# The first tiles of a decoder block, and the inputs of its router: the order of the work and what is normed first

### What does this kernel compute?

```python
def rms_norm(x, g):
    xf = x.astype(jnp.float32)
    y = xf * lax.rsqrt(jnp.mean(xf * xf, axis=-1, keepdims=True) + EPS)
    return (y * g.astype(jnp.float32)).astype(x.dtype)

# in reference():
    u = rms_norm(h, g_mix[i]) @ w_in[i]                  # 512x1024 @ 1024x1988
    ...                                                  # sparse attention beside a causal convolution
    h = h + jnp.concatenate([attn, conv], axis=-1) @ w_out[i]
    y = moe(rms_norm(h, g_ffn[i]).reshape(B * S, D), w_router[i], ...)   # 32 experts, top 4
    h = h + y.reshape(B, S, D)
    ...                                                  # gated per-layer embedding, final norm
# in moe():
    logits = (x @ w_router).astype(jnp.float32) + b_router.astype(jnp.float32)
    top_v, top_e = lax.top_k(logits, TOP_K)
    gates = jax.nn.softmax(top_v, axis=-1)
```

### What does the change do?

Three things. The first stage is ordered tile by tile: each tile is normed, transposed and split before the next, the first products with w_in start when the first tile is split, and the transposes of the fourth tile stand between the products of the second and the third. The router reads h itself instead of its normed rows: the gain g_ffn is multiplied into the router's weights (`wrg_done`, one new operation on VectorE, its gain loaded by one more small transfer), and the row's inverse root is multiplied onto the logits (`logits`). The transposes of h and the router's products are placed among the last products with w_out. The normed rows are still made and stored, for the experts.

```diff
--- before.py
+++ after.py
@@ -91,7 +91,7 @@
 
 
         cst = sb("cst", [P, NCONST])
-        par = sb("par", [P, 152])
+        par = sb("par", [P, 160])
         gbc = sb("gbc", [P, D])
         h = sb("h", [P, NT, D])
         with ExitStack() as s0:
@@ -121,7 +121,7 @@
             m8 = sb("m8", [P, 8], F32, s1)
             attn = sb("attn", [P, 512], F32, s1)
             stage = sb("stage", [P, 128], F32, s1)
-            stage2 = sb("stage2", [28, 128], F32, s1)
+            stage2 = sb("stage2", [36, 128], F32, s1)
             wr = sb("wr", [P, NK, NE], F32, s1)
             diag = sb("diag", [P, DIAGS, P], F32R, s1)
             tri_r = sb("tri_r", [P, 2 * P], F32R, s1)
@@ -252,6 +252,7 @@
         cr_done, crs_done, cz_done, csg_done, mix_done, mhi_done, mlo_done = (sem(n) for n in (
             "cr_done", "crs_done", "cz_done", "csg_done", "mix_done", "mhi_done", "mlo_done"))
         csum_done = sem("csum_done")
+        wrg_done = sem("wrg_done")
         h1_done, out_done = sem("h1_done"), sem("out_done")
         xn_out = sem("xn_out")
         rlog_done, rex_in, rex_out, sel_done, pos_done, gates_done = (sem(n) for n in (
@@ -592,7 +593,8 @@
                     act.wait_ge(sq_done, n)
                 junk = (rl[:, 0:2, :] if n < NT else lg[:, :, :]).rearrange("p a n -> p (a n)")
                 nc.scalar.activation(junk, h[:, n % NT, :], ACT.Square, accum_out=st[:, 0, n % NT:n % NT + 1]).then_inc(sq_done, 1)
-                root(n)
+                if n < NT:
+                    root(n)
 
             def root(n):
 
@@ -613,21 +615,28 @@
                    None if c < SPLIT1 else c - SPLIT1 + 1, 2 * ATT_W if c < 4 else 2048)
 
             act.dma_start(stage[0:TAPS * NJ, :], conv_dw_w[0].rearrange("k (j c) -> (k j) c", j=NJ)).then_inc(s_stage, 16)
-            for v, r0, r in ((conv_glu_b, 0, 8), (conv_dw_b, 8, 4), (conv_ln_g, 12, 4), (conv_ln_b, 16, 4), (g_ple, 20, 8)):
+            for v, r0, r in ((conv_glu_b, 0, 8), (conv_dw_b, 8, 4), (conv_ln_g, 12, 4), (conv_ln_b, 16, 4), (g_ple, 20, 8), (g_ffn, 28, 8)):
                 act.dma_start(stage2[r0:r0 + r, :], v[0].rearrange("(j c) -> j c", j=r)).then_inc(s_stage, 16)
-            for t in range(NT):
-                squares(t, s_x[t], 16)
+            def x_split(t):
+                for q in range(2):
+                    act.wait_ge(tp_done, 2 * t + q + 1)
+                    nc.scalar.activation(t_four(0, 4 * q, t), ps[:, t + 4 * q, :].rearrange("p (k c) -> p k c", k=4),
+                                         ACT.Copy).then_inc(thi_done, 1)
+
+            squares(0, s_x[0], 16)
+            squares(1, s_x[1], 16)
             act.wait_ge(par_tp, 1)
             nc.scalar.activation(par[:, 0:124], ps[:, 7, 0:124], ACT.Copy).then_inc(par_in, 1)
-            nc.scalar.activation(par[:, 124:152], ps[:, 7, 128:156], ACT.Copy).then_inc(par_in, 1)
+            nc.scalar.activation(par[:, 124:160], ps[:, 7, 128:164], ACT.Copy).then_inc(par_in, 1)
             act.wait_ge(par_in, 2)
             nc.scalar.activation(par_round, par[:, 0:TAPS * NJ], ACT.Copy).then_inc(parr_done, 1)
-            for n in range(2 * NT):
-                if n == 4:
-                    hi1(0)
-                act.wait_ge(tp_done, n + 1)
-                t, k0 = n // 2, 4 * (n % 2)
-                nc.scalar.activation(t_four(0, k0, t), ps[:, n, :].rearrange("p (k c) -> p k c", k=4), ACT.Copy).then_inc(thi_done, 1)
+            x_split(0)
+            squares(2, s_x[2], 16)
+            x_split(1)
+            hi1(0)
+            squares(3, s_x[3], 16)
+            x_split(2)
+            x_split(3)
             for c in range(1, 6):
                 hi1(c)
             act.wait_ge(rest_done, 1)
@@ -742,23 +751,21 @@
             nc.scalar.activation(bup[0:64, :], bup_raw, ACT.Copy).then_inc(buphi_done, 1)
             act.wait_ge(s_bdn, 32)
             nc.scalar.activation(bdn_hi[:, :], bdn_raw, ACT.Copy).then_inc(bdhi_done, 1)
-            act.wait_ge(s_wr, 32)
+            act.wait_ge(wrg_done, 1)
             nc.scalar.activation(wr2[:, :, 0:NE], wr[:, :, :], ACT.Copy).then_inc(wr2_hi, 1)
 
-            for t in range(NT + 2):
-                if t >= 2:
-                    if t == 2:
-                        act.wait_ge(bup_done, 1)
-                        act.wait_ge(bdlo_done, 1)
-                    for q in range(2):
-                        n = 2 * (t - 2) + q
-                        act.wait_ge(tp_done, 2 * NT + n + 1)
-                        if t >= 4:
-                            act.wait_ge(xr_done, t - 3)
-                        nc.scalar.activation(xr_hi[:, t % 2, 4 * q:4 * q + 4, :],
-                                             ps[:, n, :].rearrange("p (k c) -> p k c", k=4), ACT.Copy).then_inc(thi_done, 1)
-                if t < NT:
-                    squares(NT + t, h1_done, t + 1)
+            act.wait_ge(bup_done, 1)
+            act.wait_ge(bdlo_done, 1)
+            for t in range(NT):
+                squares(NT + t, h1_done, t + 1)
+                for q in range(2):
+                    n = 2 * t + q
+                    act.wait_ge(tp_done, 2 * NT + n + 1)
+                    if t >= 2:
+                        act.wait_ge(xr_done, t - 1)
+                    nc.scalar.activation(xr_hi[:, t % 2, 4 * q:4 * q + 4, :],
+                                         ps[:, n, :].rearrange("p (k c) -> p k c", k=4), ACT.Copy).then_inc(thi_done, 1)
+                root(NT + t)
             def split_first(m):
 
                 hi(m, split_hi(m), raw_slot(m), 16 * (raw_before(m) + 1), C0 + m - SPLIT1 + 1 if m < SPLIT1 else C0)
@@ -1018,18 +1025,27 @@
                 lo(c, w_lo[:, c % SPLIT1, :], w_hi[:, c % SPLIT1, :], raw_a[:, raw1(c), :], 2 * ATT_W if c < 4 else 2048)
 
             dve.wait_ge(s_gbc, 16)
-            for t in range(NT):
+            def x_norm(t):
                 rms(t, t, 0, sq_done, ms_done, rs_done)
                 normed(xn[:, t, :], t, 0, gbc[:, :]).then_inc(xn_done, 1)
+
+            def x_lo_split(t):
+                for q in range(2):
+                    dve.wait_ge(thi_done, 2 * t + q + 1)
+                    V.tensor_tensor(t_four(1, 4 * q, t), ps[:, t + 4 * q, :].rearrange("p (k c) -> p k c", k=4),
+                                    t_four(0, 4 * q, t).bitcast(F32), ALU.subtract).then_inc(tlo_done, 1)
+
+            x_norm(0)
+            x_norm(1)
+            x_lo_split(0)
+            x_norm(2)
+            x_lo_split(1)
+            lo1(0)
+            x_norm(3)
+            x_lo_split(2)
             dve.wait_ge(parr_done, 1)
             V.tensor_tensor(par_lo, par[:, 0:TAPS * NJ], par_round.bitcast(F32), ALU.subtract).then_inc(parlo_done, 1)
-            for n in range(2 * NT):
-                if n == 4:
-                    lo1(0)
-                dve.wait_ge(thi_done, n + 1)
-                t, k0 = n // 2, 4 * (n % 2)
-                V.tensor_tensor(t_four(1, k0, t), ps[:, n, :].rearrange("p (k c) -> p k c", k=4),
-                                t_four(0, k0, t).bitcast(F32), ALU.subtract).then_inc(tlo_done, 1)
+            x_lo_split(3)
             for c in range(1, 6):
                 lo1(c)
 
@@ -1219,6 +1235,9 @@
                 dve.wait_ge(mhi_done, j + 1)
                 V.tensor_tensor(t_lo(NJ + j, slice(0, SEQ)), acc[:, j, :], t_hi(NJ + j, slice(0, SEQ)).bitcast(F32),
                                 ALU.subtract).then_inc(mlo_done, 1)
+            dve.wait_ge(s_wr, 32)
+            V.tensor_tensor(wr[:, :, :], wr[:, :, :], par[:, 152:160].unsqueeze(2).broadcast_to([P, NK, NE]),
+                            ALU.mult).then_inc(wrg_done, 1)
             lo1(11)
 
             dve.wait_ge(buphi_done, 1)
@@ -1235,23 +1254,27 @@
                                     xr_hi[:, t % 2, 4 * q:4 * q + 4, :].bitcast(F32), ALU.subtract).then_inc(tlo_done, 1)
 
 
-            for t in range(NT + 1):
-                if t < NT:
-                    if t < NT - 1:
-                        dve.wait_ge(out_done, t + 1)
-                    else:
-                        dve.wait_ge(used, C0)
-                    V.tensor_tensor(h[:, t, :], h[:, t, :], ps[:, 2 * t:2 * t + 2, :].rearrange("p a n -> p (a n)"),
-                                    ALU.add).then_inc(h1_done, 1)
+            def ffn_norm(t):
+                rms(NT + t, t, 0, sq_done, ms_done, rs_done)
+                normed(xn[:, t, :], t, 0, gbc[:, :]).then_inc(xn_done, 1)
+
+            for t in range(NT):
+                if t < NT - 1:
+                    dve.wait_ge(out_done, t + 1)
+                else:
+                    dve.wait_ge(used, C0)
+                V.tensor_tensor(h[:, t, :], h[:, t, :], ps[:, 2 * t:2 * t + 2, :].rearrange("p a n -> p (a n)"),
+                                ALU.add).then_inc(h1_done, 1)
                 if t == 1:
                     dve.wait_ge(s_gbc, 32)
                 if t >= 1:
-                    rms(NT + t - 1, t - 1, 0, sq_done, ms_done, rs_done)
```

(86 more changed lines are left out.)

### What did one profiled run look like?

How to read it: one execution, slowest core, us unless ns; L and a number is a source line. 1 busy time by engine, 2 the same in 40 slices (tenths; PEclk the granted TensorE clock), 3 DMA queues, 4 the chain that set the end, 5 groups by cost and what they waited for, 6 DMA issues and landing times.

```text
span 1595.2 us, 20989 instructions
## 1 busy us (share of the span) xinstructions
PE 1527.4 (96%) x7006; PEld 1246.3 (78%) x7006; DVE 1358.9 (85%) x1330; ACT 1054.7 (66%) x976; POOL 310.0 (19%) x262
## 2 busy tenths in 40 slices
PE   5889999899999999999999999999999999999986
PEld 4767788777888888888888888888888888888765
DVE  4498886679998999999999989999999999899855
ACT  4235664536777777777777777777777777777645
POOL 0031001022223222222222232222222222320000
PEclk8989999779999999999999999999999999999998
DMA  6111002358999999999999999999999999999931
GB/s 249 53 53 53 28 1 86 119 228 319 363 351 362 359 360 360 361 351 358 351 353 360 357 366 360 360 365 361 356 361 348 354 370 353 364 367 362 360 121 66
DMA packets 93364, 455.87 MB, mean 286 GB/s; under 512 B 13296, under 2 KB 13960, under 8 KB 60488
## 3 DMA queue, kind: packets, MB, share of 16 engines
q1 hardware_dynamic: 83728, 437.66, 73.3%
q0 software_dynamic: 9216, 16.80, 2.8%
q10 hardware_dynamic: 376, 0.86, 0.2%
HBM read 451.08 MB, written 20.97 MB: 296 GB/s over the span
## 4 chain that ended last, share of the span: by engine, by line
PE 88%; DVE 7%; ACT 2%; DMA 2%; issue 2%; SPq 0%; DVEq 0%; ACTq 0%; POOLq 0%
PE ps L1539 25%; PE ps L1541 25%; PE ps L1543 25%; PE ps L1831 2%; PE ps L1836 2%; PE ps L1802 2%; PE ps L1666 1%; PE ps L1824 1%; DVE h L1448 1%; PE ps L1657 1%; PE ps L1694 1%; DVE work L1103 1%; PE ps L1598 1%; DVE w_lo L1014 1%; PE ps L1695 1%
## 5 line engine op out<-in xcount | busy, mean ns | idle before, releaser
L1014 DVE TENSOR_TENSOR w_lo<-raw_a,w_hi 128x2048 fp32r<-128x2048 f32 (+1 forms) x265 | 606.7, 2305 | 88.6 <-ACT w_hi L608 86.3
L608 ACT ACTIVATE w_hi<-raw_a 128x2048 fp32r<-128x2048 f32 (+1 forms) x269 | 514.3, 1917 | 172.9 <-PE ps L1543 172.8
L1014 DVE TENSOR_TENSOR w_lo<-raw_b,w_hi 128x2048 fp32r<-128x2048 f32 x128 | 292.9, 2290 | 44.8 <-ACT w_hi L608 44.7
L1539 PE MATMUL ps<-w_hi,x_hi 128*128 128x512 f32 x1024 | 288.6, 404 | 1.5 <-DVE x_lo L1350 1.5
L608 ACT ACTIVATE w_hi<-raw_b 128x2048 fp32r<-128x2048 f32 x128 | 245.2, 1917 | 61.5 <-PE ps L1543 61.5
L1541 PE MATMUL ps<-w_lo,x_hi 128*128 128x512 f32 x1024 | 279.6, 395 | 0.0
L1543 PE MATMUL ps<-w_hi,x_lo 128*128 128x512 f32 x1024 | 279.2, 394 | 0.0
L1543 PEld LDWEIGHTS ps<-w_hi,x_lo 128*128 128x128 f32 x1024 | 192.7, 188 | 45.7
L1541 PEld LDWEIGHTS ps<-w_lo,x_hi 128*128 128x128 f32 x1024 | 192.8, 188 | 45.5
L1539 PEld LDWEIGHTS ps<-w_hi,x_hi 128*128 128x128 f32 x1024 | 186.5, 189 | 38.6 <-DVE x_lo L1350 1.8
L1539 PE MATMUL ps<-w_hi,a_hi 128*128 128x512 f32 x512 | 161.5, 397 | 3.0 <-DVE w_lo L1014 3.0
(11 more groups left out here) (253 smaller groups left out, 1839.4 us busy)
## 6 DMA issues: line engine op xcount, KB each, us to landing
raw_a<-in_w_up_dram SPq DMA_DIRECT2D x192, 1024.0 KB, 6.9
raw_b<-in_w_up_dram SPq DMA_DIRECT2D x64, 1024.0 KB, 7.0
raw_b<-in_w_down_dram SPq DMA_DIRECT2D x64, 1024.0 KB, 7.2
raw_a<-in_w_down_dram SPq DMA_DIRECT2D x64, 1024.0 KB, 8.7
raw_a<-in_w_in_dram SPq DMA_DIRECT2D x4, 1024.0 KB, 5.3
raw_a<-in_w_out_dram SPq DMA_DIRECT2D x4, 1024.0 KB, 5.0
raw_a<-in_w_in_dram SPq DMA_DIRECT2D x4, 964.0 KB, 12.8
y<-y_rows SPq DMA_DIRECT2D x3, 1024.0 KB, 10.6
```

The lines of the kernel that those rows point to most:

```text
L608: nc.scalar.activation(dst[:, 0:width], raw[:, 0:width], ACT.Copy).then_inc(hi_done, 1)
L1014: V.tensor_tensor(dst[:, 0:width], raw[:, 0:width], high[:, 0:width].bitcast(F32), ALU.subtract).then_inc(lo_done, 1)
L1539: mm(o, l_hi, r, start=start, stop=False)
```

### How long did it take before?

| | before |
|---|---|
| device time, median of 3 runs | 1595.69 us (1594.88 to 1600.63) |
| device time of the profiled execution | 1597.03 us |
| its span | 1595.2 us |
| PE busy (TensorE matmul) | 1527.4 us, 96% |
| DVE busy (VectorE) | 1358.9 us, 85% |
| ACT busy (ScalarE) | 1054.7 us, 66% |
| mean granted TensorE clock | 0.969 of full speed |

### What did the forecast say?

The prediction took the changed stages to be bound by latency, with TensorE waiting on single tiles, and the expert part by TensorE. First stage 2.6 plus router 4.4 made 7 us, thus 1588.7 us, range 1584.0 to 1593.5.

### Faster or slower?

The kernel needs nearly the same time, 0.38% less.

| | before | after |
|---|---|---|
| device time, median | 1595.69 us (7 runs, 1594.88 to 1600.63) | 1592.83 us (7 runs, 1589.4 to 1593.76) |
| span of the profiled execution | 1595.2 us | 1587.6 us |
| mean granted TensorE clock in it | 0.969 | 0.974 |

The ratio of the times is 0.9962, with a 95% interval of 0.9951 to 0.9973: 6.1 us faster, between 4.3 and 7.8. The profiled execution took 1589.4 us, the fastest of the seven; its span is 7.6 us shorter than that of before, which is more than the typical gain. The predicted 7.0 us lie inside the interval; the predicted 1588.7 us is 4.1 us under the median. The two medians are only 2.9 us apart, because the seven times of before fall in two groups, four at 1594.9 to 1595.7 and three at 1599.4 to 1600.6, and its median lies in the lower one; the means, 1597.5 and 1591.9, are 5.6 us apart.

The account below looks back on a forecast made before the run.

Parts of the forecast that it names:

- The transposes of h need no norm and lie between the products: Router on TensorE: transposes wait for no norm and stand among the w_out products; last router product at about 301.5 us.
- The fourth tile's norm, at 303: Router on VectorE: the fourth norm, done ahead of the logits, comes at about 303 us, 6 us earlier.
- The exponential is held by three weight splits and a table load on ScalarE: Router: behind 5.50 us of splits and a 1.28 us load, it ends near 308.8; VectorE's multiplication gains 4.4 us, not 6.
- The first stage gives 2.6 us: First products start about 3.6 us earlier; the fourth tile's transposes give back about 1.0 us; net 2.6 us.
- TensorE bounds the expert part, so a shift stays: Expert part: bound by TensorE, so everything behind shifts with the earlier stages; the full 7 us was counted.
- The feared fall of the clock during the last products with w_out: Strongest way to a slower kernel: interleaving brings half clock there, costing about 10 us more, time near 1599 us.

### Why the prediction came close, and where its steps failed

The kernel became 6.1 us faster (ratio 0.9962, 0.9951 to 0.9973), and 7.0 had been forecast, at 1588.7 us; the median measured was 1592.83.

The main cause is that TensorE gets the router's work before its clock falls to half: the transposes and the router's products stand among the last products with w_out, and ScalarE and VectorE are ordered to match. The stretch in question goes from the first addition of the products with w_out to h, on VectorE, to MAX8, which finds the largest logits. It took 28.16 us before and 23.02 in the change. With the router's part alone, and the first stage as before, it was 23.02 too, and the kernel took 0.9981 of the time of before (0.9970 to 0.9991), which is 3.0 us; both traces are of the fastest execution of their kernel, so the 5.14 us in them can be more than is typical. With the router on un-normed rows but all work in its old place and order, it was 28.64, and the ratio 1.0014 (1.0002 to 1.0026). In the trace of the kernel before, TensorE went to half clock 13.7 us after that first addition, with three tiles of router products and two tiles' transposes to come; in that of the change at 17.4 us, with one tile's products to come. That the clock is what costs is shown by one kernel of which three executions were traced: with normed rows, and the first tile's transposes behind the third tile's last products, the same stretch took 22.74 and 22.68 us where the clock fell at 19.7 and 19.8 us, and 27.31 where it fell at 13.0.

The change's placement was not timed apart from the rest of the router's part. With normed rows and the first transposes behind the third tile's last products the ratio was 0.9992 (0.9977 to 1.0007), and with un-normed rows at that same place, ScalarE and VectorE in their old order, 1.0000 (0.9990 to 1.0010). The change has the first transposes one tile earlier, 2.6 us after the first addition to h; with normed rows they could start only 5.9 us after it, as they waited for the norm. So un-normed rows are what makes that place possible without a wait, but no run has normed rows there, and whether the gain needs them stays open.

The steps of the prediction:

- The transposes of h need no norm and lie between the products. These two were taken together, and the first without the second pays nothing: with un-normed rows in the old place the logits began 0.1 us earlier and the kernel was slower, 1.0014. The prediction named the half clock of before but gave it no term in the sum. It had the last router product end at 301.5, less the 4.1 us by which all work stood earlier at the first addition to h 297.4; measured was 298.8. The last tile's products took 3.56 us at half clock, and the tile's before them 1.94 at full. That the forecast was no further off is because three of the four tiles did get full speed in this order.
- The fourth tile's norm, at 303, is what the logits wait for, 6 us earlier than before. They did begin 6.0 us earlier, the 4.1 us set aside, but behind TensorE: the norm had ended at 298.14, and the logits began at 298.88, released by the last router product. The number came out, the wait was another.
- The exponential is held by three weight splits and a table load on ScalarE, which costs 1.6 us. This step failed. The exponential did stand behind them, but it ended at 303.84, and VectorE came to the multiplication that needs it at 303.91, 0.49 us after the first of the four scans ahead of it, as before. ScalarE made the fourth root at 296.62, about 0.9 us sooner than forecast (301.6 less 4.1), and the scaled logits took 0.87 us more than the old ones (1.52 against 0.65 from their start to the MAX8), which the sum did not have. So this part of the path gave 5.1 us and not 4.4.
- The first stage gives 2.6 us, and everything behind shifts with it. The first product came 4.3 us earlier, not 3.6; the fourth tile's transposes and the wait behind them took it back to 2.66 at VectorE's split of the fourth weight chunk. That agrees with the term, but the trace of before is a late one there: against all seven traces of kernels with an untouched first stage it is 1.7 to 2.8. The shift behind it was not safe. With the first stage alone the time was 0.9998 (0.9988 to 1.0008), at most 1.9 us less. Those seven traces have the first addition to h anywhere between 279.15 and 281.81 us, with half clock at different places before it. The 4.12 us that the change's trace shows at that point are therefore not the first stage's alone; how much is chance and how much belongs to the kernels stays open.
- TensorE bounds the expert part, so a shift stays. 9.27 us of shift at the MAX8 became 7.7 at the end. About 1.0 us went in the first expert: the clock returned to full at 336.2 before and at 328.9 after, 7.3 us earlier, while the work stood 9.3 us earlier, so that more of it ran at half clock. About 0.2 went by 371 us, nothing between there and 1481, and 0.4 between 1481 and 1491, at the end of the experts; no run isolates these.
- The feared fall of the clock during the last products with w_out did not come: the pairs took 0.47 us as before.

That the sum came out near the measured value is in part luck: a gain that was put too low (the router, and the first product) met losses that were not in it (the clock's return, and a first-stage gain that the times hardly show). What stays open is how the measured 6.1 us divide. The two parts alone give 0.3 and 3.0 us, which add up to 3.3, each with about 1.6 us either way, and the change's own interval begins at 4.3. The two intervals overlap, and the kernel before had a mean 0.8 us lower beside the two parts than beside the change, so nothing shows that the parts give more together than alone.

The Trainium skill, "TensorE: Matmul & The Clock Gate", section "What's actually happening", says that the clock gate follows how busy TensorE has been, and judges this on a grid of its own that doesn't start with the kernel. By that rule the same program can lose its clock at different points, and the three traced executions agree: 19.7, 13.0 and 19.8 us after the same addition.

### What carries over to other kernels?

Before a latency chain is shortened, look at the granted clock in it: when TensorE alternates with other engines on tiles, the work to be moved first is what would come after its clock falls, and it is moved between dense products, not just made ready earlier. Making an input ready earlier gave nothing here (1.0014 with the router on un-normed rows in the old place); with the order of all three engines changed too it was 0.9981. A wait for one tile at a time instead of for all four is a small edit, and was worth no less than the whole reordering of the first stage, as far as intervals of about 0.001 either way tell (0.9987 against 0.9998 alone, 0.9958 against 0.9962 with the router's part). A trace of one execution doesn't stand for a kernel whose clock falls at different points: set its time beside the other runs first.

### What did the runs show of the hardware?

- One program (normed rows, first transposes behind the third tile's last products), with the same gap of 0.61 us on TensorE, went to half clock 13.0 us after a given instruction in one execution and 19.7 us after it in another, and one stretch took 27.31 and 22.74 us.
- A PE that the profile shows as busy can stay at half clock: between 309 and 329 us of the trace after it was busy 18.44 of 20 us, at a clock of 0.50. The Trainium skill, "TensorE: Matmul & The Clock Gate", section "What's actually happening", has a busy TensorE at the full clock; in this stretch the measurement differs. Its work there is mixed: products with 64-row weights, four of 128x512 with `sel`, transposes, 128x4 results, and from 322.9 us on a first expert's full products. What of this the half clock goes with was not tried.
- The granted clock at the start of a trace can be wrong: after the change it is given as 1.00 from 20 to 25 us, while the products start about 0.4 us apart up to 23.9 us and 0.22 us apart from 25.5 on.
- The mean clock goes with much of the spread of the kernel before. Of its 30 runs beside four of the experiments, the six with a mean clock of 0.972 took 1594.8 to 1595.2 us, and the four with 0.967 or 0.968 took 1598.9 to 1600.3; in between it tells less, as the fifteen with 0.969 or 0.970 took 1594.8 to 1600.2. A part that is worth 2 us is hard to see in times of such a kernel, and easy in two traces, though not safe from chance there.
